# Slots, order and banks of three helper steps in a software-pipelined DeltaNet block

## The edit

- ScalarE, `dscores`: the four masked copies of the small inverses (`det`) go from slot 18 to slot 17; the copy `tokens(1)` stays in slot 18.
- ScalarE, `dprep`: the two logarithms and two exponentials of the norms go from slot 11 to slot 10.
- TensorE and VectorE, `dprep`: the sums of squares go to banks 1 and 2 instead of 4 and 3, with the waits on those banks' last readers.
- GpSimd: the two products `EB` go from slots 18 and 19 to 6 and 7, the sum of squares of x and the final norm's products from slot 20 to 16.

```diff
--- before.py
+++ after.py
@@ -2190,24 +2190,24 @@
 
         def gp_xsum(gp, k):
 
-            yield from idle(20)
+            yield from idle(16)
             gp.wait_ge(s_gp, ngp.n)
             gp.wait_ge(s_dv, ndv["nx", "mix2", 7])
             gp.tt(V2_ if k else SQG, x3[:, k, :], x3[:, k, :], MUL).then_inc(s_gp, ngp())
             if k:
                 gp.wait_ge(s_gp, ngp.n)
                 gp.tt(SQG, SQG, V2_, ADD).then_inc(s_gp, ngp("sumx", k))
-            yield from idle(12)
+            yield from idle(16)
 
         def gp_xnormed(gp, hd):
 
-            yield from idle(20)
+            yield from idle(16)
             for k in {5: (0, 1, 2), 6: (3, 4, 5), 7: (6, 7)}.get(hd, ()):
                 gp.wait_ge(s_ac, nac["r1"])
                 gp.tt(x3[:, k, :], x3[:, k, :], R1_, MUL).then_inc(s_gp, ngp())
                 gp.wait_ge(s_gp, ngp.n)
                 gp.ts(x3[:, k, :], x3[:, k, :], col("final_g", k), None, MUL, None).then_inc(s_gp, ngp("xf", k))
-            yield from idle(12)
+            yield from idle(16)
 
 
 
@@ -2293,12 +2293,15 @@
             left[1] = (s_dv, ndv["dge", hd])
             yield
             yield from idle(3)
-            for i in (1, 0):
-                pe.wait_ge(s_ac, nac["dsq", hd, i])
-                pe.wait_ge(*((s_dv, ndv["dsb", hd - 1, i]) if hd else left[3]))
-                pe.mm(BK[3 + i][:, :], C("ones"), RW[i], True, True).then_inc(s_pe, npe("dss", hd, i))
-                if i:
-                    yield
+            pe.wait_ge(s_ac, nac["dsq", hd, 1])
+            pe.wait_ge(*left[1])
+            pe.mm(BK[1][:, :], C("ones"), RW[1], True, True).then_inc(s_pe, npe("dss", hd, 1))
+            left[1] = (s_dv, ndv["dvar", hd, 1])
+            yield
+            pe.wait_ge(s_ac, nac["dsq", hd, 0])
+            pe.wait_ge(*left[2])
+            pe.mm(BK[2][:, :], C("ones"), RW[0], True, True).then_inc(s_pe, npe("dss", hd, 0))
+            left[2] = (s_dv, ndv["dvar", hd, 0])
             yield from idle(24)
 
         def gp_dprep(gp, hd):
@@ -2307,7 +2310,7 @@
             else:
                 gp.wait_ge(s_dv, ndv["gates"])
             gp.tt(DG_, per_chunk(GG2[:, :, hd]), dover8("d_tri"), MUL).then_inc(s_gp, ngp("dg", hd))
-            yield from idle(18)
+            yield from idle(6)
             if hd:
                 gp.wait_ge(s_dv, ndv["dsb", hd - 1, 1])
             gp.wait_ge(s_ac, nac["de", hd])
@@ -2315,7 +2318,7 @@
             yield
             gp.wait_ge(s_gp, ngp.n)
             gp.tt(EB[:, :, 0, :], EB[:, :, 1, :], dover8("d_tri", 64), MUL).then_inc(s_gp, ngp("eb", hd))
-            yield from idle(13)
+            yield from idle(25)
 
         def ac_dprep(ac, hd):
             RW, QK = RWs[hd % 2], QKs[hd % 3]
@@ -2339,14 +2342,14 @@
             yield
             ac.wait_ge(s_dv, ndv["dem", hd])
             ac.act(E_, E_, EXP).then_inc(s_ac, nac("de", hd))
-            yield from idle(6)
+            yield from idle(5)
             for i in (1, 0):
                 ac.wait_ge(s_dv, ndv["dvar", hd, i])
                 ac.act(RW[i], RW[i], LN).then_inc(s_ac, nac("dln", hd, i))
             for i in (1, 0):
                 ac.wait_ge(s_ac, nac["dln", hd, i])
                 ac.act(RW[i], RW[i], EXP, scale=-0.5).then_inc(s_ac, nac("dr", hd, i))
-            yield from idle(21)
+            yield from idle(22)
 
         def dv_dprep(dv, hd):
             RW, QK = RWs[hd % 2], QKs[hd % 3]
@@ -2359,10 +2362,10 @@
             dv.stt(E_, E_, 0.0, dover8("perm", 64), ALU.min, ADD).then_inc(s_dv, ndv("dem", hd))
             yield from idle(4)
             dv.wait_ge(s_pe, npe["dss", hd, 1])
-            dv.ts(RW[1], BK[4][:, :], 1e-6, None, ADD, None).then_inc(s_dv, ndv("dvar", hd, 1))
+            dv.ts(RW[1], BK[1][:, :], 1e-6, None, ADD, None).then_inc(s_dv, ndv("dvar", hd, 1))
             yield
             dv.wait_ge(s_pe, npe["dss", hd, 0])
-            dv.ts(RW[0], BK[3][:, :], 1e-6, None, ADD, None).then_inc(s_dv, ndv("dvar", hd, 0))
+            dv.ts(RW[0], BK[2][:, :], 1e-6, None, ADD, None).then_inc(s_dv, ndv("dvar", hd, 0))
             yield from idle(3)
             for i, g in ((1, 1.0), (0, 128 ** -0.5)):
                 dv.wait_ge(s_ac, nac["dr", hd, i])
@@ -2459,12 +2462,13 @@
 
             yield from idle(6)
             tokens(0)
-            yield from idle(7)
+            yield from idle(6)
             ac.wait_ge(s_dv, ndv["dinv", hd])
             for k in range(2):
                 for h, i in zip(half, ("p i c -> p c i", "p i c -> p i c")):
                     m = ac.act(of16(TTf)[h, :, 16 * k:16 * k + 16], DXI[h, :, :].rearrange(i), COPY, scale=parity(k, h))
                     m.then_inc(s_ac, nac() if k == 0 or h == half[0] else nac("det", hd))
+            yield
             tokens(1)
             yield from idle(8)
             ac.wait_ge(s_pe, npe["dt", hd, 4])
```

## What the kernel has to compute

```python
def l2_norm(t): ...                      # x * rsqrt(sum(x*x) + 1e-6)

def gated_deltanet_branch(qkv, z, b_in, a_in, conv_w, a_log, dt_bias, o_gain):
    qkv = jax.nn.silu(centred_depthwise_conv(qkv, conv_w))      # 5 taps
    ...
    q, k, v = l2_norm(heads(q)), l2_norm(heads(k)), heads(v)
    ...

def chunk_gated_delta_rule(q, k, v, g, beta):
    ...
    decay = jnp.where(tril, jnp.exp(jnp.where(tril, diff, 0.0)), 0.0)
    lower = jnp.where(strict, jnp.einsum('bhnik,bhnjk->bhnij', k_beta, kc) * decay, 0.0)
    t_inv = lax.linalg.triangular_solve(eye + lower, ...)       # unit lower triangle
    u = t_inv @ v_beta
    w = t_inv @ (k_beta * jnp.exp(gc)[..., None])
    intra = jnp.where(tril, jnp.einsum('bhnik,bhnjk->bhnij', qc, kc) * decay, 0.0)
    ...
    def step(state, xs):
        w_i, u_i, intra_i, qd_i, ks_i, gl_i = xs
        v_new = u_i - w_i @ state
        o_i = qd_i @ state + intra_i @ v_new
        state = state * jnp.exp(gl_i)[..., None, None] + jnp.swapaxes(ks_i, -1, -2) @ v_new
        return state, o_i
```

## The kernel as it stood

| | |
|---|---|
| median of 3 runs | 3426.88 us (3424.09 to 3428.21) |
| profiled execution, time / span | 3424.09 us / 3422.3 us |
| busy share PE / DVE / ACT / POOL | 95% / 48% / 22% / 11% |
| chain that ended last | PE 84%, DVE 7%, ACT 4%, DMA 3%, issue 1% |
| stretch 2050 to 2100 us: PE, DVE, ACT, POOL busy | 48.94, 35.07, 14.99, 8.49 us |

### One profiled run, no edit

One profiled execution on the slowest core, in us unless ns is written; L12 is line 12 of the kernel. 1 busy time (PEld: TensorE's weight loads), 2 busy tenths in 40 slices (PEclk: granted clock), 3 DMA queues, 4 the chain that ended last, 5 costly groups with the idle time before them and its releaser, 6 DMA issues.

```text
span 3422.3 us, 45629 instructions
## 1 busy us (share of the span) xinstructions
PE 3264.1 (95%) x19462; PEld 2053.6 (60%) x19462; DVE 1636.2 (48%) x3209; ACT 753.3 (22%) x1572; POOL 365.5 (11%) x282
## 2 busy tenths in 40 slices
PE   7999988999999998999999999999999999899999
PEld 3455556888884656788887455545445546444344
DVE  4565665779643226688822666674212215211011
ACT  2333332210003025311001333232123310201111
POOL 0011110222000000122100211113000001000000
PEclk9999998999999999999999999998999999899999
DMA  6322203356641320156622211000211114799997
GB/s 203 123 75 64 70 7 109 109 159 196 191 148 50 86 74 1 50 165 187 190 87 64 62 38 37 26 26 1 71 56 43 60 50 149 296 421 421 421 421 281
DMA packets 355771, 452.46 MB, mean 132 GB/s; under 512 B 25712, under 2 KB 282992, under 8 KB 331760
## 3 DMA queue, kind: packets, MB, share of 16 engines
q1 hardware_dynamic: 355568, 449.55, 38.3%
HBM read 445.27 MB, written 4.20 MB: 131 GB/s over the span
## 4 chain that ended last, share of the span: by engine, by line
PE 84%; DVE 7%; ACT 4%; DMA 3%; issue 1%; SPq 0%; POOLq 0%; POOL 0%; DVEq 0%; ACTq 0%
PE bank L79 83%; DMA A<-in_w_up 2%; ACT A L87 2%; DVE A L70 1%; DVE A L76 1%; PE bank L82 1%; ACT A L86 1%; DVE A L73 1%; DMA W<-in_w_up 1%; DVE A L2023 1%; ACT SM L87 0%; DVE H L70 0%; DMA W<-in_mod_w 0%; DVE X L76 0%; DMA A<-in_x 0%
## 5 line engine op out<-in xcount | busy, mean ns | idle before, releaser
L79 PE MATMUL bank<-A 64*64 64x64 f32 (+6 forms) x8800 | 907.3, 287 | 69.5 <-ACT A L87 38.0
L79 PEld LDWEIGHTS bank<-A 64*64 64x64 f32 (+3 forms) x8800 | 685.2, 156 | 361.5 <-issue 102.6
L79 PE MATMUL bank<-A,W 128*128 128x256 f32 (+1 forms) x2240 | 724.8, 478 | 8.4 <-DMA W<-in_rw_g 7.2
L79 PE MATMUL bank<-H,W 128*128 128x512 f32 (+2 forms) x1712 | 653.0, 525 | 20.6 <-ACT H L87 14.4
L79 PEld LDWEIGHTS bank<-A,W 128*128 128x128 f32 x2240 | 419.2, 191 | 262.4 <-issue 215.7
L87 ACT ACTIVATE A<-bank 128x512 f32<-128x512 f32 (+4 forms) x469 | 194.0, 418 | 1322.9 <-PE bank L79 1226.7
L79 PEld LDWEIGHTS bank<-H,W 128*128 128x128 f32 (+1 forms) x1712 | 308.3, 190 | 259.7 <-issue 226.9
L79 PE MATMUL bank<-A,H 128*64 128x512 f32 (+2 forms) x1224 | 309.6, 572 | 6.1 <-DMA A<-in_w_up 3.4
L70 DVE TENSOR_TENSOR A<-bank,A 128x256 f32<-128x256 f32 (+1 forms) x350 | 157.8, 462 | 192.6 <-PE bank L79 172.5
L87 ACT ACTIVATE A<-A 128x512 f32<-128x512 f32 (+1 forms) x238 | 137.4, 610 | 376.1 <-DVE A L70 359.6
L70 POOL TENSOR_TENSOR A<-A 128x512 f32<-128x512 f32 (+1 forms) x103 | 147.0, 1434 | 666.7 <-PE bank L82 357.9
(11 more groups left out here) (189 smaller groups left out, 2614.1 us busy)
## 6 DMA issues: line engine op xcount, KB each, us to landing
A<-in_w_gate SPq DMA_DIRECT2D x47, 1024.0 KB, 22.4
W<-in_mod_w SPq DMA_DIRECT2D x45, 1024.0 KB, 7.3
A<-in_w_up SPq DMA_DIRECT2D x42, 1024.0 KB, 19.1
A<-in_w_down SPq DMA_DIRECT2D x35, 1024.0 KB, 27.1
W<-in_mlp_up SPq DMA_DIRECT2D x64, 512.0 KB, 5.4
W<-in_mlp_down SPq DMA_DIRECT2D x128, 256.0 KB, 3.9
W<-in_w_mod SPq DMA_DIRECT2D x24, 1024.0 KB, 5.3
W<-in_w_up SPq DMA_DIRECT2D x22, 1024.0 KB, 19.0
```

The lines of the kernel that those rows point to most:

```text
L79: return self.e.matmul(o, l, r, start=start, stop=stop, skip_group_check=True)
```

## A guess before measuring

The prediction took TensorE to pace the middle of DeltaNet. Mask copies against the removed wait (+4.9 us), logarithms (+2 us) and free banks were summed to about +6.5 us, giving 3433 us, between 3423 and 3441.

## Timing with the edit

The kernel now needs 0.82% more time.

The changed kernel takes 3451.56 us (median of 4 runs, 3448.60 to 3454.84) beside 3425.49 us for the kernel before in the same series: a ratio of 1.0082 (95% interval 1.0068 to 1.0096), 26 us slower by the medians and about 28 us by the ratio. That is slower, as forecast, but well above the range of 3423 to 3441 us.

What follows compares the result with a forecast made beforehand.

Steps and rivals of the forecast that it cites:

- the move of GpSimd's products: DeltaNet rounds 3 to 7: takes them away from VectorE's two instructions; with earlier mask copies removes at most 1.06 us.
- the new banks for the sums of squares: Sums of squares in other banks: cost nothing, since the banks' last readers are over a microsecond ahead.
- the logarithms: ScalarE slot 10, ahead of the copy: the next projection waits some 0.3 us in seven rounds, +2 us.
- the copy behind the mask copies: ScalarE slot 17: copy out of bank 0 ends at 2075.8 instead of 2073.3; TensorE waits about 1.7 us, six rounds.
- TensorE's wait of 1.06 us: Middle of DeltaNet, rounds 3 to 7: wait for VectorE's right side of the state step; at most 1.06 us removed.
- what the mask copies cost on balance: ScalarE slot 17: 1.7 us of wait in six rounds against 1.06 us saved in five, +4.9 us.
- terms of 4.9 and 2 us: ScalarE's order: +4.9 us for mask copies against the state step's wait, +2 us for logarithms and exponentials.

## Looking back

### Why the prediction had the direction and missed the size

**The main cause of the miss.** The forecast of +6.5 us held only what ScalarE's new order does, and saw in the move of GpSimd's products nothing but that they leave the place where they had been in the way. It did not cost the place to which they went. GpSimd's four products (two for the decay, the squares of x and their sum) now lie on the triangular solve, a row of short VectorE products that each depend on the one before and read two tensors from SBUF. Each is held until the GpSimd product beside it ends: a pair that takes 0.44 us took 2.33, and eight of them in round 2 of the pipeline (a round takes every stage one head further) took 5.69 us instead of 1.90. That fits the rule of the Trainium skill, page "SBUF — State Buffer", section "Who interferes with whom", that a two-input VectorE instruction and a GpSimd instruction that reads SBUF exclude each other for a whole instruction. With GpSimd's slots put back and everything else changed the kernel took 3435.97 us, 0.29% over the kernel before instead of 0.82%, and 12.5 of the 24.3 us lost from round 2 on were gone in the trace. That is close to the 3433 us of the forecast, which was in effect one for the change without GpSimd's part: the direction was right, but half of the loss came from where the forecast saw only a gain.

**The step that failed outright** was that the new banks for the sums of squares cost nothing because their last readers were over a microsecond ahead. They were, in the profile of the kernel before (1.24 us for bank 2). In the changed kernel the read of bank 2 stands behind the held products on VectorE, and TensorE stood 1.55 us for it in an ordinary round (one of rounds 4 to 7, where all five stages overlap; 61.62 us before). Slack that was read from the old trace was used up by another part of the same change. The banks alone are not the cause, though: with only the banks put back the kernel took 3454.94 us, since ScalarE's logarithms, now ahead of the copy out of bank 0, wait for the same late VectorE and TensorE then waits 1.71 us for that copy. With only the logarithms put back it stayed at 3452.88 us. With both put back an ordinary round went from 2.40 us over before to 0.62. Either way is enough to carry the delay; it needs both old ones to keep it off TensorE. And GpSimd's early slots alone, on the old banks and the old order, cost only 0.09%, though the solve was held just as long: the hold hurts where something carries it to TensorE (rounds 3 to 7), or where VectorE sets the pace itself (4.1 us in round 2, 1.6 of them by a lowered clock, and 5.1 us behind round 7).

**Right: the copy behind the mask copies.** The forecast put the mask copies (ScalarE's four masked copies of the small inverses, 2.53 us) ahead of the copy out of bank 0 into the convolution's buffer and had TensorE wait about 1.7 us for it; the trace has 1.70 us. It came in five rounds and not in six: in round 2 TensorE itself was late, and waited 0.80 us for the copy, as before (0.81). Also right: TensorE's wait of 1.06 us for VectorE ahead of a step of the recurrence's state disappears.

**Mis-sized: what the mask copies cost on balance.** The forecast set 1.7 us against 1.06 us, some 0.6 us a round. But that wait was not the mask copies' to remove: GpSimd's move alone brings it to 0.3 us since the convolution step ahead of it takes 0.75 us instead of 1.52 without a GpSimd product beside it. With only the mask copies put back an ordinary round went from 2.40 us to 1.0 us over before, so they cost 1.4 us a round. (The forecast's terms of 4.9 and 2 us also add up to 6.9 us and not to 6.5, which is small beside the miss.) The kernel then took 3438.45 us, a ratio of 1.0033. By the times alone that can't be told from the 1.0029 with GpSimd's slots put back; the trace gives GpSimd's slots 12.5 of the 24.3 us and the mask copies 8.9. The parts overlap and don't add up to the whole.

**Right in size: the logarithms.** Some 0.3 us a round was forecast for the norms' two logarithms and two exponentials, which ScalarE now does ahead of a copy out of bank 0; with GpSimd's slots put back the projection behind them came 0.2 us later. What was missed is that they also pass on a late VectorE.

**Not foreseen: the clock.** In round 2, behind a wait of 3.29 us, the granted clock of TensorE fell to 0.50, the lower of its two levels (1.2 and 2.4 GHz), and the same matmuls took 45.08 us in the round instead of 42.40: 2.7 of the 6.7 us lost there are clock, 4.0 are waits. Every measured kernel with any part of the change had a mean clock of 0.90 to 0.97 in round 2, beside 1.00 before. In one of rounds 3 to 7 of the changed kernel, and in one to four in the other runs that kept the early mask copies, the clock fell to 0.57 to 0.63 over 4 us behind a 1.7 us wait, and the round was 1.3 to 1.6 us longer. It fell in none of these five rounds where the mask copies stood in their old slot.

**Left open.** Which of GpSimd's four products does most of the harm is open, and so is why the clock fell in some of rounds 3 to 7 and not in others with the same wait. Round 2 loses most, 8.1 to 8.2 us, with the logarithms back in their old slot and the mask copies early. With the old banks TensorE then stood 7.40 us in one piece for the copy out of bank 0, since the mask copies ahead of it waited for the end of the held solve; how much the early logarithms spare there is open.

### What to carry to other kernels

When work moves from one place in a pipeline to another, cost the place where it arrives as carefully as the place that it leaves: a GpSimd operation beside a chain of short two-input VectorE operations costs VectorE up to one whole GpSimd operation for each link that it meets. Slack read from the old trace holds only if no other part of the change uses it, so work out every part's effect on the engine behind a wait first, then read the waits. And on an engine that works in order, look at what a moved instruction now stands in front of: here 2.53 us of copies put ahead of a 0.6 us copy that frees a bank cost TensorE 1.7 us a round.

### What the runs showed of the hardware that was not expected

- A VectorE product of about 0.22 us with both inputs in SBUF took 1.13 to 1.22 us beside GpSimd products of 1.04 to 1.27 us, about one product for one; a product with one input in PSUM (0.27 us) was not touched, and GpSimd's own products did not become longer (1.04 to 1.27 us, beside 1.04 to 1.33 before).
- After a wait of 1.70 us, TensorE's granted clock fell to 0.57 and 0.59 in two 4 us stretches (with the banks put back, and in the changed kernel), and four projection instructions took 3.44 and 3.46 us instead of 1.98; after the same wait in other rounds it stayed at 1.00. After the waits of 3.29 us (changed kernel) and 7.40 us (banks and logarithms put back) in round 2 it fell to 0.50.
